# The q/k head chain split at its squares and spread over two unit steps

### What is the reference?

```python
def rms_norm(x, g):
    y = xf * lax.rsqrt(jnp.mean(jnp.square(xf), axis=-1, keepdims=True) + EPS)
    return (y * g.astype(jnp.float32)).astype(x.dtype)

def dilated_attention(q, k, v, gq, gk):
    q = rms_norm(q, gq)      # over the 64 columns of each head
    k = rms_norm(k, gk)
    ...
# second block, even layer
qa = _rmsnorm(qa.reshape(B, S, A_KV_HEADS, A_GROUP, HEAD_DIM), qn_a)
ka = _rmsnorm(ka.reshape(B, S, A_KV_HEADS, HEAD_DIM), kn_a)
qb = _rmsnorm(qb.reshape(B, S, B_HEADS, HEAD_DIM), qn_b)
kb = _rmsnorm(kb.reshape(B, S, B_HEADS, HEAD_DIM), kn_b)
```

### Which lines change?

A head's chain is cut after its squares. In the step after the head, VectorE and ScalarE evacuate it and square it, the squares now as the last thing of the step. The sum on TensorE, the logarithm and exponential on ScalarE, and the posting on VectorE stand one step later. On TensorE that sum stands after 6 products (before: 13); where the next unit is a turn, both uses of XB fall into one step, the head's sum first, and the turn's transposes at the next mark. `evacuate` waits, for heads too, until the unit two before has been posted.

```diff
         def put_off(prev, u):
-            return prev is not None and units[prev][0] in GATES and not (units[u][0] == "copy" and units[u][5][0] == "gq")
+            if prev is None:
+                return False
+            gate = units[prev][0] in GATES and not (units[u][0] == "copy" and units[u][5][0] == "gq")
+            return gate or units[prev][0] == "head"
...
# ScalarE, static
-                    if prev is not None and units[prev][0] == "head":
-                        square_head(prev)
...
-                    if pending is not None:
+                    if pending is not None and units[pending][0] == "head":
+                        continue_with(pending)
+                    elif pending is not None:
                         gate(pending)
                     pending = prev if put_off(prev, u) else None
-                    if prev is not None:
+                    head = prev is not None and units[prev][0] == "head"
+                    if prev is not None and not head:
                         continue_with(prev)
                         squares_after(ORDER[name] + 1, prev - last)
...
+                    if head:
+                        square_head(prev)
...
# VectorE, evacuate
-                if u >= 2 and units[u - 2][0] in GATES:
+                if u >= 2 and units[u - 2][0] in GATES + ("head",):
                     dve.wait_ge(posted, u - 1)
...
# VectorE, static
-                    if before is not None:
+                    if before is not None and units[before][0] in GATES:
                         gate_logarithm(before)
...
-                    if prev is not None and units[prev][0] == "head":
-                        square_head(prev)
+                    head = prev is not None and units[prev][0] == "head"
...
+
+                    if before is not None and not head:
+                        post(before)
                     if parts and ahead(prev, parts[0]):
                         att(*parts[0][1:], "early")
                         parts = [parts[0] + ("late",)] + parts[1:]
-                    if before is not None:
+                    if before is not None and head:
                         post(before)
-                    if prev is not None and not late and not first_posted:
+                    if prev is not None and not late and not first_posted and not head:
                         post(prev)
...
+                    if head:
+                        square_head(prev)
...
# TensorE, static
             def static(name):
+                head = None
                 for u, prev, parts in steps[name]:
...
-                    shared = [("shared_bank", prev)] * (prev in shared_before)
+
+                    shared = [("shared_bank", head)] * (head is not None)
+                    lead = 0 if soon else 6 if shared else 10
+                    if prev in TURNS:
+                        shared.append(("shared_bank", prev))
+                    head = prev if prev in HEADU else None
+                    lead = lead if shared else 0
                     between = parts + shared if soon else shared + parts
                     n = len(between) + 1
-                    lead = 0 if soon or not shared else 13 if units[prev][0] == "head" else 10
```

### Where does the old version spend its time?

How to read it: one execution, slowest core, us unless ns; L and a number is a source line. 1 busy time by engine, 2 the same in 40 slices (tenths; PEclk the granted TensorE clock), 3 DMA queues, 4 the chain that set the end, 5 groups by cost and what they waited for, 6 DMA issues and landing times.

```text
span 2407.2 us, 32810 instructions
## 1 busy us (share of the span) xinstructions
PE 2369.0 (98%) x13012; PEld 1921.2 (80%) x13012; DVE 1326.1 (55%) x1928; ACT 930.7 (39%) x1459; POOL 152.6 (6%) x197
## 2 busy tenths in 40 slices
PE   8999999999999999998999999999999999999999
PEld 6777777777888888876678888888888887888887
DVE  7666554787653433467765334356655556534433
ACT  5343463446342332446654223233332223422321
POOL 4001110000000000043220000000000000100000
PEclk9999999999999999999999999999999999999999
DMA  4222213222323333331023333222222212333322
GB/s 151 69 71 71 62 46 105 71 80 71 105 88 96 105 89 97 102 105 45 23 84 109 93 96 105 87 88 87 78 72 86 81 53 79 111 91 105 96 87 79
DMA packets 60639, 205.80 MB, mean 85 GB/s; under 512 B 7249, under 2 KB 7249, under 8 KB 60386
## 3 DMA queue, kind: packets, MB, share of 16 engines
q1 hardware_dynamic: 59760, 202.93, 28.0%
q10 hardware_dynamic: 754, 1.14, 0.2%
HBM read 201.94 MB, written 2.10 MB: 85 GB/s over the span
## 4 chain that ended last, share of the span: by engine, by line
PE 89%; DVE 6%; ACT 3%; issue 1%; POOL 1%; DMA 0%; SPq 0%; POOLq 0%; DVEq 0%; ACTq 0%
PE psum L1585 80%; ACT arena L757 1%; PE psum L1644 1%; PE psum L1610 1%; DVE ulo L1021 1%; PE psum L1740 1%; PE psum L1651 1%; PE psum L1693 1%; PE psum L1711 1%; PE psum L1619 1%; DVE stage L1012 0%; DVE arena L1250 0%; DVE cols L1256 0%; PE psum L1661 0%; PE psum L1657 0%
## 5 line engine op out<-in xcount | busy, mean ns | idle before, releaser
L1585 PE MATMUL psum<-hhi,whi 128*128 128x512 f32 x1640 | 647.2, 395 | 13.2 <-DVE wlo L979 10.0
L1585 PE MATMUL psum<-hlo,whi 128*128 128x512 f32 x1640 | 644.3, 393 | 0.0
L1585 PE MATMUL psum<-hhi,wlo 128*128 128x512 f32 x1640 | 643.9, 393 | 0.0
L1585 PE MATMUL psum<-uhi,whi 128*128 128x512 f32 x1392 | 548.0, 394 | 0.6 <-DVE arena L1057 0.6
L1585 PE MATMUL psum<-uhi,wlo 128*128 128x512 f32 x1392 | 545.5, 392 | 0.0
L1585 PE MATMUL psum<-ulo,whi 128*128 128x512 f32 x1392 | 544.5, 391 | 0.0
L979 DVE TENSOR_TENSOR wlo<-raw,whi 128x1024 fp32r<-128x1024 f32 (+1 forms) x399 | 465.9, 1168 | 65.9 <-ACT whi L651 33.9
L1585 PEld LDWEIGHTS psum<-hhi,whi 128*128 128x128 f32 x1640 | 308.5, 188 | 80.3 <-issue 12.2
L1585 PEld LDWEIGHTS psum<-hhi,wlo 128*128 128x128 f32 x1640 | 308.5, 188 | 64.7 <-issue 1.0
L1585 PEld LDWEIGHTS psum<-hlo,whi 128*128 128x128 f32 x1640 | 308.7, 188 | 63.4 <-issue 1.0
L944 ACT CAST whi<-raw 128x1024 fp32r<-128x1024 f32 x190 | 199.6, 1051 | 351.9 <-PE psum L1585 351.9
(11 more groups left out here) (231 smaller groups left out, 1757.1 us busy)
## 6 DMA issues: line engine op xcount, KB each, us to landing
raw<-in_packed_dram SPq DMA_DIRECT2D x359, 512.0 KB, 3.6
raw<-in_packed_dram SPq DMA_DIRECT2D x40, 256.0 KB, 2.6
x<-in_xt_dram SPq DMA_DIRECT2D x8, 256.0 KB, 7.2
out_dram<-x SPq DMA_DIRECT2D x8, 256.0 KB, 2.0
arena<-in_near_bias_dram ACTq DMA_DIRECT2D x1, 1024.0 KB, 6.3
vec<-in_vec_dram ACTq DMA_DIRECT2D x1, 44.0 KB, 4.3
arena<-in_gla_gate_up_dram ACTq DMA_DIRECT2D x1, 32.0 KB
arena<-in_gla_gate_bias_dram ACTq DMA_DIRECT2D x1, 2.0 KB
```

The source lines that it names most:

```text
L1585: mm = pe.matmul(g, w[:, u % 4, k, :], v[:, k, :], start=n == 0, stop=n == 3 * kt - 1)
```

### How fast was the old version?

| | before |
|---|---|
| time, median of 3 | 2408.84 us |
| profiled execution, own time | 2408.96 us |
| span of its profile | 2407.2 us |
| TensorE busy | 2369.0 us (98%) |
| VectorE busy | 1326.1 us (55%) |
| ScalarE busy | 930.7 us (39%) |
| GpSimd busy | 152.6 us (6%) |
| granted TensorE clock | 1.0 throughout |

### Did it help?

New time over old: 1.0052, so slower.

The changed kernel takes 2421.65 us (median of five, 2420.31 to 2424.49) against 2409.16 us before: ratio 1.0052, 95% interval 1.0041 to 1.0064. It is 12.5 us slower.

What follows compares the result with a forecast made beforehand. TensorE was taken as the bound, busy 2369.0 us of a 2407.2 us span, so only its waits could be won. The sum was 2408.8 - 13 + 15, about 2410 us, with a range of 2400 to 2418 us.

Steps and rivals of the forecast that it cites:

- About 13 us of waits for squares are taken away: TensorE before the two sums of a head's squares: 11.8 us of waits plus lost matmul overlap, about 13 us less.
- The transposes wait 1.6 to 2.0 us for the posting in seven steps and 0.6 us in two, 14 us in all: Where heads change to a turn, both using bank XB: new TensorE waits of 12.6 us and about 0.6 us in two more.
- In the second block the squares may be late; 1 us: Second block: squares now behind the attention parts on both engines may miss the sum after 6 products, adding 1 us.
- VectorE and ScalarE, behind TensorE, catch up in the stall and the waits that follow vanish: Attention steps, faster side: half the added 14 us goes, about 2403 us; chance of faster by over 0.2% 0.30.

### Why was the prediction wrong?

The forecast was 2410 us, a move of waits with hardly a change of time; the kernel takes 2421.65 us against 2409.16 before. Main cause: in the second block, where attention parts stand in every step of the pairs (q, k and v of the neighbourhood attention), VectorE and ScalarE finish the last part of a step only after TensorE has begun the next unit. The change puts a head's squares behind that part, asks for them six products (1.4 us) into the next unit, and makes the turn's transposes wait for the posting in the same step. TensorE stands still at both, and around these pauses its clock falls to 1.2 GHz. With the second block's heads left as they were, and those of the first block split, the kernel took 2403.44 us, 5.2 us under the kernel before: the whole loss, 17.7 us, is the second block's. The forecast's own terms, added up by block, give a gain of 4.6 us in the first and a loss of 5.4 us in the second; the traces show 5.8 us and 19.1 us. So the step that failed is the sum of the second block: the squares were put at 1 us, and the clock at nothing.

Point by point:

- "About 13 us of waits for squares are taken away" (the waits and lost overlaps it lists add up to 14.0 us): right in the first block only. There the nine waits for the low half of the squares, 9.2 us, are gone, and the thirteen steps concerned are 14.1 us shorter, 3.5 us more than these waits and the overlap lost at each explain; where the rest comes from stays open. In the kernel before, nine low halves took 1.20 to 2.05 us on VectorE, each beside an instruction of GpSimd such as this:

```profile
116.40 2.12 POOL L566 TENSOR_TENSOR arena<-arena,cols 128x896 f32<-128x896 f32 x1 [15.57 <-DVE cols L1269]
117.02 2.04 DVE L1021 TENSOR_TENSOR ulo<-tmp,uhi 128x512 fp32r<-128x512 f32 x1
```

  In the kernel after, the longest low half of the first block takes 0.70 us. In the second block the 2.6 us of such waits did not go but became 8.2 us.
- "The transposes wait 1.6 to 2.0 us for the posting in seven steps and 0.6 us in two, 14 us in all": near in the sum, 13.5 us in nine steps. In the first block the three long ones are 1.7 to 1.8 us and the short one 0.6 us. In the second block two were misread: after the key head of the windowed attention (layer a), VectorE writes two more copies before it signals (2.9 us of wait), and in the last step the unit has 12 products and not 24, so three stood between and not nine (1.6 us). The other three wait 0.5 to 1.4 us.
- "In the second block the squares may be late; 1 us": this term failed. The waits for squares there measured 8.2 us, up to 2.3 us at a time, 5.6 us more than before instead of less. The order of the instructions was read right, but the lateness wasn't added up: the part's softmax on VectorE, then 1.4 us of exponentials on ScalarE, then the squares on both, against 1.4 us of products. With the squares put first again they were ready, but then the logarithm stood behind the same exponentials: the waits before the transposes grew from 7.7 to 13.8 us and the kernel took 2417.47 us. With the transposes after 17 products and the squares left late it took 2412.21 us. Both edits together brought it to 2407.05 us, and late squares with the sum after 13 products and the transposes after 22 to 2408.68 us.
- The clock wasn't in the sum. After the pauses the granted clock was 0.50 for 20.5 us, products starting 0.43 us apart instead of 0.23, and TensorE was busy 9.0 us longer in the second block for the same work. With the pauses before the squares filled by 24 unused matmuls the half clock shrank to 3.4 us and the kernel was 4.4 us faster, so this is a cost of its own. In the three units that were filled it came to 5.6 us.
- "VectorE and ScalarE, behind TensorE, catch up in the stall and the waits that follow vanish", the way to a faster kernel: in part. The units right behind the long ones of the second block are shorter by 0.4 to 2.2 us each, less than the 3.5 to 6.0 us lost before them. What made a faster kernel was something else: the first block alone.

The busy share gave no warning. TensorE is at 98% before and after. The Trainium skill says in "Perfetto Trace Analysis", section "Identifying the Most-Contended Engine", that matmul busy percent is no good measure of how near to its peak TensorE is; this trace agrees, as TensorE's busy time rose by 6.7 us while the kernel became slower with the same matmuls.

### What carries over to other kernels?

Before a chain is cut and its head put last in a step, add up how late the helping engines are at the end of that step, each queue for itself; a mark "six products into the next unit" is then a deadline of 1.4 us, not a whole step of slack. If two users of one bank meet in a step, the second waits for the whole chain of the first, so leave it the room (here 3.1 us, some thirteen products), or split only where there is room: in the stretch with slack the same edit won over 5 us. When a move hands a wait on to the next stop, as the squares put first did here (8.2 us fewer before the sum, 6.1 us more before the transposes), look for the late queue that both stops stand in.

### What did the runs show of the hardware that was not expected?

TensorE's clock fell though no single pause was long. Ahead of the stretch at half clock that began at 1114.6 us the trace shows waits of 2.29 and 0.24 us, and 1.24 us more within it; in the kernel before, a single wait of 1.9 us passed at full clock. Nor does one wait decide it: the same 2.85 us before the transposes, in the same step with the same instructions, passed at full clock in the changed kernel and was followed by 3.4 us at half clock in the kernel with the added matmuls. Each stretch lasted 3.4 or 6.8 us. Matmuls whose result nobody uses, set into such a pause, made the kernel faster by 4.4 us. They show the cost and are no remedy: the two edits that shortened the pauses brought 14.6 us.
